# Delta-rule scan: scaling the first block's outputs inside the scan instead of behind it

### What is the reference?

```python
def gated_delta_rule(q, k, v, g, beta):
    ...
    def step(state, xs):
        u_c, w_c, q_c, k_c, a_c, gl = xs
        v_new = u_c - jnp.einsum('bhcd,bhde->bhce', w_c, state)
        o = jnp.einsum('bhcd,bhde->bhce', q_c, state) + jnp.einsum('bhcs,bhse->bhce', a_c, v_new)
        state = state * jnp.exp(gl)[..., None, None] + jnp.einsum('bhcd,bhce->bhde', k_c, v_new)
        return state, o
    s0 = jnp.zeros((bsz, h, dk, dv), F32)
    _, o = lax.scan(step, s0, (u, w, q_dec, k_dec, attn, g_last))
    ...
def cd_mixer(...):
    ...
    o = gated_delta_rule(...)
    o = _rms(o) * norm_w.astype(F32) * jax.nn.silu(z.astype(F32).reshape(hd))
    ...
    return jnp.concatenate([y_c, y_d.astype(h.dtype)], axis=-1) @ w_out
```

### Which lines change?

Mean squares and root of block 0 move from loop index 9 to 7 (VectorE's and ScalarE's programs), the reciprocal from 11 to 8, and the three scalings of block 0 from behind the loop to indices 9, 10 and 11, one each.

```diff
@@ ScalarE, gdn()
-                    if n == 9:
+                    if n == 7:
                         root(0)
                     act.wait_ge(c_o_mm, n + 1)
@@ VectorE, gdn()
+                def scale(n):
+                    g, b = OUT_STEPS[n]
+                    o = o_tok[:, b, 4 * g:4 * g + 4]
+                    dve.tensor_tensor(o, o, stack(S("o_inv", b * GH + 4 * g, 4), GD), ALU.mult).then_inc(o_scaled, 1)
+
                 for n in range(2, len(SCAN) + 2):
                     values(n - 2)
                     if n < len(SCAN):
                         residual(n)
                     states(n - 2)
-                    if n == 9:
+                    if n == 7:
                         mean_squares(0)
-                    if n == 11:
+                    if n == 8:
                         inverse_roots(0)
+                    if n in (9, 10, 11):
+                        scale(n - 9)
...
                 dve.wait_ge(copied, last_copy["z1"])
-                for n in range(3):
-                    scale(n)
                 mix(0)
                 mix(1)
                 mean_squares(1)
```

More of the change, by code:

```diff
@@ L2431, in o_rest @@
                         dve.sem_inc(mix_ready, 4)
[L2433 to L2436, removed]
                 def mix(n):
```

### Where does the old version spend its time?

How to read it: one execution, slowest core, us unless ns; L and a number is a source line. 1 busy time by engine, 2 the same in 40 slices (tenths; PEclk the granted TensorE clock), 3 DMA queues, 4 the chain that set the end, 5 groups by cost and what they waited for, 6 DMA issues and landing times.

```text
span 991.7 us, 24365 instructions
## 1 busy us (share of the span) xinstructions
PE 952.6 (96%) x8577; PEld 882.8 (89%) x8577; DVE 768.6 (78%) x1609; ACT 609.0 (61%) x1364; POOL 19.3 (2%) x20
## 2 busy tenths in 40 slices
PE   4999999989999999999999989999999999999997
PEld 3999988967899999888999989889897799999886
DVE  1688646687788888888888889886779788888965
ACT  2666666675776666446666676764564576666544
POOL 0000000000000000000000000113000000000000
PEclk8999999999999999999999999999999999999999
DMA  9856683638755555893576644232217666555553
GB/s 345 309 181 218 240 354 129 234 132 297 287 199 180 180 189 176 296 339 125 171 250 218 208 163 172 72 100 95 65 58 280 215 239 198 178 190 175 189 188 128
DMA packets 56467, 197.38 MB, mean 199 GB/s; under 512 B 6275, under 2 KB 8483, under 8 KB 56268
## 3 DMA queue, kind: packets, MB, share of 16 engines
q1 hardware_dynamic: 56396, 196.41, 57.2%
HBM read 195.30 MB, written 1.09 MB: 198 GB/s over the span
## 4 chain that ended last, share of the span: by engine, by line
PE 84%; DVE 6%; DMA 3%; ACT 3%; issue 2%; SPq 1%; DVEq 0%; ACTq 0%
PE proj L611 58%; PE acc L611 25%; DMA raw<-in_w_stream 2%; DVE w_lo L1820 1%; DMA ada_long<-in_ada_stream 1%; SPq L472 1%; ACT w_hi L1331 1%; DVE yn L1993 0%; DVE x L2000 0%; DVE conv L1896 0%; PE acc L944 0%; DVE scores L2065 0%; ACT zs L1566 0%; PE acc L1057 0%; DVE o_t L2443 0%
## 5 line engine op out<-in xcount | busy, mean ns | idle before, releaser
L1820 DVE TENSOR_TENSOR w_lo<-raw,w_hi 128x512 fp32r<-128x512 f32 x522 | 354.1, 685 | 66.6 <-ACT w_hi L1331 64.8
L611 PE MATMUL proj<-h_hi,w_hi 128*128 128x256 f32 x1384 | 394.7, 285 | 1.5 <-DVE w_lo L1820 1.1
L1331 ACT ACTIVATE w_hi<-raw 128x512 fp32r<-128x512 f32 x522 | 322.7, 624 | 119.3 <-PE acc L611 96.3
L611 PE MATMUL proj<-h_hi,w_lo 128*128 128x256 f32 x1384 | 392.6, 284 | 0.0
L611 PE MATMUL proj<-h_lo,w_hi 128*128 128x256 f32 x1384 | 392.6, 284 | 0.0
L611 PEld LDWEIGHTS proj<-h_hi,w_hi 128*128 128x128 f32 x1384 | 266.3, 192 | 2.6 <-ACT h_hi L1480 1.2
L611 PEld LDWEIGHTS proj<-h_lo,w_hi 128*128 128x128 f32 x1384 | 266.5, 193 | 0.3
L611 PEld LDWEIGHTS proj<-h_hi,w_lo 128*128 128x128 f32 x1384 | 266.3, 192 | 0.0
L611 PE MATMUL acc<-w_hi,a_hi 128*128 128x512 f32 x304 | 121.1, 398 | 3.5 <-DVE w_lo L1820 3.5
L611 PE MATMUL acc<-w_lo,a_hi 128*128 128x512 f32 x304 | 118.7, 390 | 0.0
L611 PE MATMUL acc<-w_hi,a_lo 128*128 128x512 f32 x304 | 118.5, 390 | 0.0
(11 more groups left out here) (339 smaller groups left out, 1144.3 us busy)
## 6 DMA issues: line engine op xcount, KB each, us to landing
raw<-in_w_stream SPq DMA_DIRECT2D x264, 512.0 KB, 3.4
ada_long<-in_ada_stream SPq DMA_DIRECT2D x44, 512.0 KB, 6.8
ada_first<-in_ada_stream SPq DMA_DIRECT2D x24, 512.0 KB, 5.0
ada_mid<-in_ada_stream SPq DMA_DIRECT2D x8, 512.0 KB, 7.6
ada_ssd<-in_ada_stream SPq DMA_DIRECT2D x8, 512.0 KB, 5.0
ada_out<-in_ada_stream SPq DMA_DIRECT2D x8, 512.0 KB, 5.6
ada_ssd<-in_ada_stream SPq DMA_DIRECT2D x8, 256.0 KB, 12.1
bias<-bias_scratch SPq DMA_DIRECT2D x2, 1024.0 KB, 5.9
```

The lines of the kernel that those rows point to most:

```text
L611: return pe.matmul(out, a, b, start=start, stop=stop, skip_group_check=True)
L1331: act.activation(hi, src, ACT.Copy).then_inc(w_rounded, 1)
L1820: dve.tensor_tensor(lo, src, hi.bitcast(F32), ALU.subtract).then_inc(w_split, 1)
```

### How long did it take before?

| | |
|---|---|
| time, median of 3 (range) | 998.11 us (995.08 to 1000.34) |
| profiled execution: time / span | 993.48 us / 991.7 us |
| busy: TensorE / VectorE / ScalarE / GpSimd | 96% / 78% / 61% / 2% |
| chain that ended last | PE 84%, DVE 6%, DMA 3%, ACT 3%, issue 2% |
| mean granted TensorE clock | 0.995 |

### What did the forecast say?

The prediction took the scan's alternation of TensorE and VectorE as the bound, a late values product holding up the next state update: 3.0 + 1.0 + 0.4 + 0.3 = 4.7 us on 998.1 gave 1002.8 us, between 999.5 and 1005.5.

### Faster or slower?

Change in run time: +0.48%.

The kernel after took 1001.43 us (median of 13 runs, 999.88 to 1003.89), the kernel before 996.44 us (median of 13 runs, 993.48 to 1000.76). The ratio is 1.0048, with a 95% interval of 1.0036 to 1.0060: 4.8 us slower (3.6 to 6.0). The two medians lie 5.0 us apart.

A forecast was written before the change was run, and what follows sets the result against it.

The forecast's parts named there:

- The mean squares wait for the last square: Behind scan step seven, mean squares need squares read out at 726.38; the next values product starts 3.1 us late, costing 3.0 us.
- slack: Between TensorE and VectorE in the scan, estimated at about 0.1 us; it cut the 3.1 us delay to 3.0 us.
- 0.17 us was put down: Time for the mean-squares product itself after the squares end at 726.38, so the values start at about 726.6.
- The reciprocal waits for a copy and a root: Behind step eight: ScalarE's copy (726.40 + 0.59), root (0.21) and reciprocal (0.23) put the next values product 1.1 us later; 1.0 us.
- One scaling fits into an idle gap: Of the three scalings moved into the scan, the one at step ten fits an idle gap.
- the others cost 0.4 and 0.3 us: The other two scalings moved into the scan cost some 0.4 and 0.3 us.
- The removal behind the scan gains nothing: Taking three 0.63 us scalings (1.90 us) from behind the scan is credited nothing, since VectorE's next mean squares wait for ScalarE.

### Why the kernel became slower, and which steps of the prediction held

The main cause is that two of VectorE's instructions now wait for ScalarE in the middle of the scan, ahead of work that TensorE needs next. In the kernel after VectorE idles 3.66 us ahead of the moved mean squares, where it waited 0.76 us for TensorE before, and 1.44 us ahead of the reciprocal; TensorE in its turn idles 2.67 us for the new values behind the first wait. With nothing but the first wait added to the old kernel it took 1000.10 us against 996.21 us (ratio 1.0043, 1.0026 to 1.0059). With the two waits left in and the scalings put back behind the scan it took 1002.24 us (ratio 1.0064, 1.0045 to 1.0084), no less than with the whole change. With mean squares and reciprocal pushed one loop index later, so that they hardly wait, and the scalings left inside the scan it took 997.76 us (ratio 1.0012, 0.9994 to 1.0029). So the waits make most of the loss. The scalings inside the scan are not free: in the traced execution of that last kernel they and the reciprocal leave 1.28 us on the stretch that holds the change, from the sixth values product of the scan to the second block's mean squares.

The prediction was 1002.8 us, 4.7 us more than before, most of it from these two waits; measured were 4.8 us (3.6 to 6.0). The forecast total was counted from 998.11 us, the median of three runs; over 13 runs the kernel before took 996.44 us, and the kernel after 1001.43 us, 1.4 us under the forecast. That the two differences meet so closely is partly luck: the sum had no term for TensorE's clock and put the scalings too low, and in the traced execution this stretch grew by 5.55 us. Point by point:

- *The mean squares wait for the last square; the values behind them start 3.1 us late, 3.0 us after slack.* Held. The values product starts 2.99 us later against the one ahead of it, and 2.95 us with that wait alone. The 0.1 us taken off as slack stood on no row, and no run shows it; instead the values start 0.09 us behind the start of the mean squares (729.82 and 729.91 us), where 0.17 us was put down.
- *The reciprocal waits for a copy and a root, 1.0 us more.* The size held where TensorE's clock stayed up: 1.05 us with the waits alone and the scalings put back. In the traced execution of the kernel after it was 1.49 us, and the clock had fallen there. The wait itself was only half seen. The root stands on ScalarE behind the copy of a scan step's outputs, and in the kernel after this copy waits for TensorE, which makes those outputs from the late values:

```profile
733.12 0.59 ACT L1702 ACTIVATE o_tok<-proj 64x512 f32<-64x512 f32 x1 [3.33 <-PE proj L611]
```

The prediction took the copy's start (726.40 us) from the trace before, where the copy followed the squares without idle time; that this gave the right size is luck. ScalarE idles 3.33 us ahead of the copy, so a root one place earlier in its program might not be waited for; this was not tried.
- *One scaling fits into an idle gap, the others cost 0.4 and 0.3 us.* The gap took the middle one whole (-0.01 us). The other two were put down too low. The last cost 0.46 us: it takes 0.69 us, and the reciprocal that left its place gave back only 0.11 us. The first shows as 0.63 us, with some of the low clock in it; without the waits and at a clock of 1.00 it cost 0.67 us together with the reciprocal.
- *The removal behind the scan gains nothing.* Held. Without these three scalings at all, outputs left unscaled, the kernel took 995.69 us against 996.21 us (ratio 1.0001). VectorE's freed time became waiting: 1.77 us for the turned outputs, which TensorE starts only at 739.72 us, behind the last output product of the scan, and 0.84 us for ScalarE, which copies and squares the second block in that time; the next mean squares need its sums.
- *Not in the sum: TensorE's clock.* This step was missing. After its 2.67 us of idling TensorE was granted about half its clock for some three microseconds in the traced execution; with the first wait alone the two scan steps at the low clock cost another 0.89 + 0.56 = 1.45 us. In the traced execution with the waits alone there was no fall at this place. How often it falls in the timed runs was not measured, so how much of the 4.8 us it makes stays open. The mean granted clock of whole runs does not settle it (medians 0.992 over 13 runs of the kernel after, 0.993 over 23 runs of the kernel before). The windows of the kernel after:

```profile
727.50:731.50 4.00, 1.33 (x24) 1.09 (x23) 1.36 (x3) 2.26 (x11) 0.00 (x0) 1.00 0.00 0
731.50:735.50 4.00, 3.78 (x44) 3.38 (x40) 2.21 (x5) 0.81 (x2) 0.00 (x0) 0.57 0.02 4
735.50:739.50 4.00, 3.69 (x65) 3.45 (x62) 2.82 (x7) 0.59 (x1) 0.00 (x0) 1.00 0.00 0
```

The columns are stretch, length, busy us of PE, PEld, DVE, ACT and POOL with counts, granted clock, DMA share and GB/s: TensorE is busy 1.33 of 4.00 us, then comes 0.57 of full clock, then 1.00 again.

The Trainium skill, "Trainium Architecture — The Big Picture", section "Inside one NeuronCore", says that each engine has its own instruction stream and that engines meet only through semaphores. The traces agree: one added semaphore wait, with no instruction moved, made VectorE's idle time ahead of a values product 3.72 us, where it was 0.76 us without it.

### What carries over to other kernels?

Idle time of an engine inside a pipelined loop is not free room: an instruction may go there only if its inputs are ready when the engine gets to it, because in an in-order stream its wait delays everything behind it. Before moving work earlier, compare the time at which its last producer ends with the time at which the next critical instruction starts now; here those were 726.38 and 723.50 us, and one loop index later made the wait 0.18 us. And ask what the place that is relieved waits for next: taking 1.90 us away from in front of a wait for another engine gave nothing.

### What did the runs show of the hardware?

At the wait for the first block's squares TensorE idled for nearly the same length in three kernels, and the 4 us window that starts 0.8 to 0.9 us behind it had different granted clocks: 2.64 us and then 0.58 with the first wait alone, 2.67 us and then 0.57 in the kernel after, 2.71 us and then 1.00 with the two waits alone.

Nor does a fall of the clock need the change. At the first values product of the scan, where all six traced programs are the same, TensorE idles 1.53 or 1.54 us in every trace. Behind it the clock stayed at 1.00 in four traces, and fell to 0.50 in two: the kernel after and the one with the two waits alone. The same 16 matmuls there, first in the kernel before, then in the kernel after:

```profile
706.40 1.09 PE L611 MATMUL acc<-v_new,k_tok 128*64 128x128 f32 x16 [1.54 <-DVE v_new L2377]
708.19 1.97 PE L611 MATMUL acc<-v_new,k_tok 128*64 128x128 f32 x16 [1.54 <-DVE v_new L2377]
```

From the first values product to the sixth it is 14.51 us in the four traces and 16.14 and 16.06 us in the two. A single trace therefore mixes such falls with what a change does. Whether chance alone put it into both traces with the two waits stays open. What the lower of the two levels (1.2 and 2.4 GHz) costs shows again in the PE rows of the kernel with the first wait alone:

```profile
730.19 1.76 PE L611 MATMUL proj<-state,conv 128*64 128x128 f32 x16
731.78 1.04 PE L611 MATMUL acc<-v_new,k_tok 128*64 128x128 f32 x16
```

(The first row lies mostly in the low stretch, the second, with as many matmuls of the same size, behind it.) The Trainium skill, "TensorE: Matmul & The Clock Gate", section "Part 1: The HAM clock gate (the "warmup" mystery)", says that the clock is at one of two levels by recent activity and that the number of slow matmuls varies from run to run of the same kernel. The traces agree on the two levels (0.50 and 1.00), and the same instructions at the first values product were granted 1.00 in four traces and 0.50 in two; no single kernel has two traces here.
